# Branch weight tiles in pairs of one side, with the wait for the delta rule's norm at the second side

## The edit

The plan of the weight stream now has the branch tiles as a0 a1 b0 b1 a2 a3 b2 b3, where it had a0 b0 a1 b1 and so on. TensorE makes four column blocks of side a, then the same four of side b, and waits for `rn_o` before side b. VectorE's merges follow: four gate-times-a operations into the four `tmpA` buffers, then for each of the four column blocks gate times b and the sum. A `tmpA` buffer is written again only after the sum four column blocks earlier. The number of matmuls, merge operations and bytes of weights stays as it was.

```
+BR_TILES = 2
...
     branch = []
-    for a, b in zip(full("w_a"), full("w_b")):
-        branch += [a, b]
+    for h in range(0, NQ, BR_TILES):
+        branch += full("w_a")[h:h + BR_TILES] + full("w_b")[h:h + BR_TILES]
@@ -1929,21 +1930,23 @@
 
 
         def pe_branches(E, P, blk, R=None):
-            E.wait_ge("ret_g", blk); E.wait_ge("rn_o", (blk, 1))
+            E.wait_ge("ret_g", blk)
             if R:
-                E.wait_ge("ret_g", SB); E.wait_ge("rn_o", SB)
-            for h in range(NQ):
-                ia, ta = pe_w(E)
-                ib, tb = pe_w(E)
-                for j in range(CPT):
-                    key = (blk, "br", h * CPT + j)
-                    pe_fm(E, key + ("a",), ta, 8, WC, j, P.ORg, P.tb, ("br_a", key), ia if j == CPT - 1 else None)
-                    pe_fm(E, key + ("b",), tb, 8, WC, j, P.OGg, P.tb, ("br_b", key), ib if j == CPT - 1 else None)
-                    if R:
-                        key = (SB, "br", h * CPT + j)
-                        pe_fm(E, key + ("a",), ta, 8, WC, j, R.ORg, R.tb, ("br_a", key), ia if j == CPT - 1 else None)
-                        pe_fm(E, key + ("b",), tb, 8, WC, j, R.OGg, R.tb, ("br_b", key), ib if j == CPT - 1 else None)
-                    yield
+                E.wait_ge("ret_g", SB)
+            for h0 in range(0, NQ, BR_TILES):
+                for side in "ab":
+                    if side == "b":
+                        E.wait_ge("rn_o", (blk, 1))
+                        if R:
+                            E.wait_ge("rn_o", SB)
+                    for h in range(h0, h0 + BR_TILES):
+                        i, t = pe_w(E)
+                        for j in range(CPT):
+                            for T, who in ((P, blk),) + (((R, SB),) if R else ()):
+                                key = (who, "br", h * CPT + j)
+                                x = (T.ORg if side == "a" else T.OGg)
+                                pe_fm(E, key + (side,), t, 8, WC, j, x, T.tb, ("br_" + side, key), i if j == CPT - 1 else None)
+                            yield
 
         def dve_branches(E, P, blk, R=None):
             E.wait_ge("gate", (blk, "ga", 7)); E.wait_ge("gate", (blk, "gb", 7))
@@ -1951,25 +1954,34 @@
                 for b in range(NS - 3, NS):
                     E.wait_ge(f"s_ret_out{b % 3}", b)
                 E.wait_ge("s_og", NS - 1)
-            for c in range(8):
-                dve_merge(E, P, (blk, "br", c), c)
-                if R:
-                    dve_merge(E, R, (SB, "br", c), c)
-                yield
-
-        def dve_merge(E, P, key, c):
-            r = c % 2
+            both = ((P, blk),) + (((R, SB),) if R else ())
+            n = BR_TILES * CPT
+            for c0 in range(0, 8, n):
+                for c in range(c0, c0 + n):
+                    for T, who in both:
+                        dve_merge_a(E, T, (who, "br", c), c)
+                    yield
+                for c in range(c0, c0 + n):
+                    for T, who in both:
+                        dve_merge_b(E, T, (who, "br", c), c)
+                    yield
+
+        def dve_merge_a(E, P, key, c):
+            if c >= 4:
+                E.wait_ge("br", key[:2] + (c - 4,))
             E.wait_ge("mm", key + ("a",))
-            E.e.scalar_tensor_tensor(out=P.tmpA[r][:], in0=P.GA[:, c * P.tb:(c + 1) * P.tb], scalar=1.0, in1=pb(K.bank(key + ("a",)), P.tb),
+            E.e.scalar_tensor_tensor(out=P.tmpA[c % 4][:], in0=P.GA[:, c * P.tb:(c + 1) * P.tb], scalar=1.0, in1=pb(K.bank(key + ("a",)), P.tb),
                                      op0=ALU.add, op1=ALU.mult).then_inc(*K.to("br_a", key))
+
+        def dve_merge_b(E, P, key, c):
             E.wait_ge("mm", key + ("b",))
-            E.e.scalar_tensor_tensor(out=P.tmpB[r][:], in0=P.GB[:, c * P.tb:(c + 1) * P.tb], scalar=1.0, in1=pb(K.bank(key + ("b",)), P.tb),
+            E.e.scalar_tensor_tensor(out=P.tmpB[c % 2][:], in0=P.GB[:, c * P.tb:(c + 1) * P.tb], scalar=1.0, in1=pb(K.bank(key + ("b",)), P.tb),
                                      op0=ALU.add, op1=ALU.mult).then_inc(*K.to("br_b", key))
             E.wait_ge("br_a", key); E.wait_ge("br_b", key)
-            E.e.tensor_tensor(out=P.MF[:, c * P.tb:(c + 1) * P.tb], in0=P.tmpA[r][:], in1=P.tmpB[r][:], op=ALU.add).then_inc(*K.to("br", key))
+            E.e.tensor_tensor(out=P.MF[:, c * P.tb:(c + 1) * P.tb], in0=P.tmpA[c % 4][:], in1=P.tmpB[c % 2][:], op=ALU.add).then_inc(*K.to("br", key))
 
         def act_branches(E, P, blk):
-            yield from range(8)
+            yield from range(16)
```

## What the kernel has to compute

```
y_a = (silu(rg) * groupnorm(o_r) * ret_gn_g) @ w_branch_a      # retention side, "a"
o_g = rmsnorm(o_g, gdn_norm_g) * silu(z)
y_b = o_g.reshape(b, t, GDN_V) @ w_branch_b                    # delta-rule side, "b"
merged = sigmoid(ga) * y_a + sigmoid(gb) * y_b
x = x + merged @ w_out
x = x + cross_attn(rmsnorm(x, norm_x_g), mk, mv, w_xq, w_xo)
x = x + swiglu(rmsnorm(x, norm_ffn_g), w_gate, w_up, w_down)
```

## Where the time went without the edit

| | before |
|---|---|
| two timed runs | 2968.3 and 3111.1 us (median 3039.7) |
| profiled execution, its time / its span | 2949.9 / 2948.1 us |
| TensorE matmul busy | 2125.1 us (72%) |
| VectorE busy | 1714.4 us (58%) |
| ScalarE busy | 1308.6 us (44%) |
| granted TensorE clock, mean of a core | 0.832 to 0.846 |
| DMA, mean rate | 184 GB/s |
| chain that ended last | TensorE 43%, VectorE 21%, DMA 15%, issue 10%, ScalarE 8% |

### One profiled run, no edit

The page is one execution under the profiler, slowest core; times in us unless marked ns, Lnnn a source line. Parts: engine busy times, 40 slices in busy tenths (PEclk is TensorE's granted clock), DMA queues, the critical chain, the costliest instruction groups (busy, mean ns, idle before and its releaser), DMA issues.

```text
span 2948.1 us, 57253 instructions; the slowest of 8 cores (2914.4 to 2948.1 us)
## 1 busy us (share of the span) xinstructions
PE 2125.1 (72%) x19157; PEld 1755.4 (60%) x19157; DVE 1714.4 (58%) x3570; ACT 1308.6 (44%) x3007; POOL 153.0 (5%) x281
## 2 busy tenths in 40 slices
PE   3755565676687869677867887776877696778677
PEld 2544444555475758555756666665756585657566
DVE  1535554754456766686567656766667656765632
ACT  2334564344432644275435554365336443654321
POOL 1100000000000000010001000000001000100000
PEclk8876665787797989788978778988988897889799
DMA  9996898397974716583558435772668165835445
GB/s 187 201 222 146 184 207 192 106 222 166 155 235 146 243 60 224 189 298 102 185 188 267 150 124 196 235 234 77 209 214 280 58 224 179 287 100 177 163 141 176
DMA packets 147402, 541.92 MB, mean 184 GB/s; under 512 B 18944, under 2 KB 21200, under 8 KB 146240
## 3 DMA queue, kind: packets, MB, share of 16 engines
q1 hardware_dynamic: 117648, 412.06, 42.6%
q0 software_dynamic: 29472, 126.19, 20.4%
HBM read 541.78 MB, written 75.83 MB: 209 GB/s over the span
## 4 chain that ended last, share of the span: by engine, by line
PE 43%; DVE 21%; DMA 15%; issue 10%; ACT 8%; DVEq 1%; SPq 0%; POOL 0%; ACTq 0%; POOLq 0%
PE PS L425 22%; DMA wslot<-scr 5%; PE PS L434 5%; PE PS L2043 4%; DMA wslot<-w_in 2%; DVE tmpA_p L1313 2%; DMA XF_p<-sgdn 2%; DMA scr<-wslot 2%; PE PS L832 1%; DVE hnT_p L409 1%; PE PS L1572 1%; DMA WB_p<-cmv 1%; PE PS L1573 1%; ACT xn_p L385 1%; DMA mkp<-OG_p 1%
## 5 line engine op out<-in xcount | busy, mean ns | idle before, releaser
L425 PE MATMUL PS<-hnT_p,wslot 128*128 128x256 bf16 x7424 | 966.9, 294 | 144.4 <-DVE hnT_p L409 48.4
L425 PEld LDWEIGHTS PS<-hnT_p,wslot 128*128 128x128 bf16 x7424 | 767.5, 105 | 300.9 <-issue 165.1
L1313 DVE SCALAR_TENSOR_TENSOR tmpA_p<-CIN_p,CF,tmpA_p 128x256 f32<-128x256 f32 x576 | 278.9, 484 | 62.5 <-DVE tmpA_p L1313 1.9
L2152 DVE TENSOR_TENSOR FA_p<-tmpA_p,PS 128x256 bf16<-128x256 f32 x176 | 72.8, 417 | 178.8 <-PE PS L425 111.8
L2043 PE MATMUL PS<-wslot,FA_p 128*128 128x256 bf16 x1408 | 163.5, 273 | 12.1 <-DVE FA_p L2152 6.5
L1572 PE MATMUL PS<-WA_p,WB_p 128*128 128x128 bf16 (+1 forms) x512 | 107.2, 266 | 74.7 <-ACT WA_p L1676 35.4
L2043 PEld LDWEIGHTS PS<-wslot,FA_p 128*128 128x128 bf16 x1408 | 135.9, 98 | 30.6 <-issue 15.3
L434 PE MATMUL PS<-wslot,FA_p 128*128 128x256 bf16 x1024 | 130.0, 280 | 18.9 <-DVE FA_p L1927 10.9
L417 PE MATMUL PS<-CB,xn_p 128*128 128x128 bf16 x400 | 40.1, 278 | 135.4 <-DVE xn_p L400 135.3
L2097 ACT ACTIVATE tmpA_p<-PS 128x256 f32<-128x256 f32 x176 | 66.8, 384 | 139.0 <-PE PS L425 137.1
L1261 ACT ACTIVATE QKVB_p<-tmpA_p 128x256 bf16<-128x256 f32 x192 | 80.0, 417 | 102.7 <-DVE tmpA_p L1313 101.0
(11 more groups left out here) (433 smaller groups left out, 4450.7 us busy)
## 6 DMA issues: line engine op xcount, KB each, us to landing
wslot<-scr SPq DMA_DIRECT2D x652, 512.0 KB, 4.9
wslot<-w_in POOLq DMA_DIRECT2D x36, 512.0 KB, 15.4
scr<-wslot SPq DMA_DIRECT2D x36, 512.0 KB, 12.0
XF_p<-cmk POOLq DMA_DIRECT2D x16, 1024.0 KB, 6.8
wslot<-scr SPq DMA_DIRECT2D x32, 384.0 KB, 5.5
ORX_p<-xp POOLq DMA_DIRECT2D x8, 1024.0 KB, 7.0
XF_p<-xp POOLq DMA_DIRECT2D x8, 1024.0 KB, 7.0
yp<-XF_p POOLq DMA_DIRECT2D x8, 1024.0 KB, 8.8
```

The lines of the kernel that those rows point to most:

```text
L425: ins = E.e.matmul(pb(b, ntok), lhsT=wv(t, k, ncols, j * 128, 128), rhs=src[:, k * ntok:(k + 1) * ntok], start=(k == 0), stop=(k == nk - 1))
L1313: E.e.scalar_tensor_tensor(out=CACC[r][:], in0=CIN[cc % 8][:, i:i + TB], scalar=cw[:, i * 24 + cc:i * 24 + cc + 1], in1=CACC[r][:], op0=AL ...
L2152: E.e.tensor_tensor(out=P.FA[:, c * P.tb:(c + 1) * P.tb], in0=P.tmpA[c % 4][:], in1=pb(K.bank(key), P.tb), op=ALU.mult).then_inc(*K.to("ff ...
```

## A guess before measuring

VectorE's merges were to set the end of the branches. Seven blocks at some 5.9 us, 41 us, came off the profiled 2949.9 us; with an allowance for runs without a profile, 2915 us, range 2885 to 2975 us.

## Timing with the edit

The edit saved 0.9% of the run time.

The changed kernel took 2926.9 us (median of 15 runs) against 2953.7 us before (median of 14): 0.991 of the time before, with a 95% interval of 0.9883 to 0.9938. That is 27 us less. The forecast took 41 us off the profiled execution's 2949.9 us, added some 6 us for runs without a profile, and so came to 2915 us, in a range of 2885 to 2975 us. In some executions of either kernel the cores of one die or of both show a lower granted clock and the time is up to 6% longer; these count in the medians, but not in the ratio and its interval.

A forecast was written before the change was run, and what follows sets the result against it.

The forecast's parts named there:

- The cause: In front of the branch projections: TensorE idles 51.5 us in 8 waits for the norm; retention side's work moves ahead of it.
- both parts that were forecast: Branch projections: four groups run in the idle gap, taking the slow starts; 12 groups left, 10.5 us, where 16 took 16.8.
- At the slow pace they need 6.8 us, so they nearly fill the gap: TensorE's gap before the norm arrives: four groups at 1.7 us need 6.8 us, against 6.49 us idle.
- VectorE then sets the end, 5.9 us a block: End of the branches: 24 merges of 0.42 us after the next block's normed rows, ending near 2481.5 instead of 2487.4.
- Four accumulators a side fit the eight banks, so no new wait: PSUM in the branch projections: four accumulators a side fit the eight banks, so no new wait was seen.
- The first block's share may be lost: Path after the first block: it waits for weight tiles, 37.73 us at one place, so that block's gain may not count.
- 41 us against 27: Whole kernel: 7 of eight blocks at some 5.9 us give 41 us off the profiled execution's 2949.9 us.
- The way to the other side: TensorE clock after the norm: all 12 groups stay at 1.7 us, 3.6 us more in each of eight blocks, 2979 us.

## Review

### Why the prediction was right, and where it was off

**The cause: right.** The forecast said that TensorE stood idle some 6.4 us a block in front of the branch projections for the delta rule's norm, and that side a's work, which needs only the retention output, would fill that. It did: TensorE's wait for the norm fell from 51.5 to 15.8 us (in one block it waits 3.5 us for a merge instead, see below), and the branch stages from 187.3 to 149.7 us in the sum of eight blocks. With the wait put back in front of side a and all else of the change kept, the kernel took 1.0009 of the time before (interval 0.9975 to 1.0043), while the change takes 0.991. So the work in front of the moved wait is the cause, and the new order of tiles and merges gains nothing without it. The order does set how much work that is: with one tile a side, two groups of eight matmuls in front of the wait instead of four, 0.9969 was left.

**What the gain is made of: both parts that were forecast.** Before, TensorE's first groups of matmuls behind the wait of 6.4 us ran at half pace, 1.7 us from start to start, and the later ones 0.87 us. The forecast had this slow start moving into the idle time. In a control, the old kernel repeated its first group in the gap, with the results overwritten, and its real work stayed behind the wait. With four such useless groups the branches took 171.4 us and the kernel 0.996 of the time before; with six, 167.9 us. So of the 37.6 us, keeping TensorE busy gives 15.9 us (19.4 with six groups), and that the work is useful gives the other 21.7 (18.2). The first part holds some 2.5 us that are not pace, because the first real matmul also follows the norm sooner, by 0.15 us instead of 0.46. In the changed kernel itself the slow starts behind the wait cost 4.0 us in seven blocks where they had cost 15.1. The granted clock of one block before the change shows the slow start, in the idle time and over the matmuls behind it (PEclk, the number in front of the last two):

```profile
core 3: us, PE busy (x) PEld busy (x) DVE busy (x) ACT busy (x) POOL busy (x), PEclk, DMA share, GB/s
2463.00:2469.50 6.50, 0.02 (x1) 0.02 (x1) 5.01 (x5) 5.08 (x8) 0.00 (x0) 0.50 0.61 199
2469.50:2486.40 16.90, 16.89 (x133) 14.13 (x134) 10.22 (x24) 0.21 (x1) 0.00 (x0) 0.84 0.54 175
```

The Trainium skill, "TensorE: Matmul & The Clock Gate", section "What's actually happening", says that the default state is the throttled one and that activity releases it. The trace agrees: 0.50 was granted in the idle 6.5 us and 0.84 over the 16.9 us of matmuls behind it.

**"At the slow pace they need 6.8 us, so they nearly fill the gap": wrong in size.** The norm's own 16 matmuls run just before, and side a follows them with no pause, so part or all of it is already at full pace: 3.66 and 4.86 us for the four groups in two blocks. That left waits of 3.27 and 1.72 us there, and 15.8 us in all. In the block with the wait of 3.27 us the groups behind it started slowly again, the first four 5.08 us instead of 3.66, and so it was in 19 of the 56 blocks without sample tokens (seven blocks on eight cores). The forecast had all groups behind the wait at full pace.

**"VectorE then sets the end, 5.9 us a block": right in two blocks of three.** In the 37 blocks with no slow start behind the wait the branches took 17.3 to 17.6 us, some 5.7 us less than the mean of 23.0 before. In one of them VectorE's merges waited for TensorE once, for 0.21 us. In the 19 others they took 18.7 to 20.5 us, because TensorE still held the merges up (in one block twice, 0.45 us each), and the mean gain of the seven blocks is 5.1 us. With two more useless groups in the rest of the gap the typical block shortened from 17.3 to 17.1 us, and in the one looked at no merge waited for a matmul: VectorE's 24 operations, 9.7 us behind the next block's normed rows, are the floor.

**"Four accumulators a side fit the eight banks, so no new wait": wrong for one block.** In the block in which the sample tokens ride along, side a makes four groups for the prompt and four for the samples and holds all eight PSUM banks. Side b then waited 3.48 us for VectorE, which makes the norm and the next block's rows first; the norm's output had been there 2.7 us earlier. That block gained 1.8 us instead of 5.9. With one tile a side, and so half as many accumulators held, it took 23.7 us instead of 24.4, and side b waited for the norm alone.

**"The first block's share may be lost": wrong.** Block 0 gained 5.2 us, and the stretch behind it, with its 37.8 us wait for a weight tile, took 327.0 us against 326.5 before (medians of the cores). Weight tiles that arrive late there didn't take the gain back.

**41 us against 27.** The forecast took seven blocks at 5.9 us, 41 us. The branch stages gave 37.6 us and, in a second profiled execution, 38.0. That this is near is partly luck: the block with the sample tokens paid little and the others 5.1 us each instead of 5.9, but the first block, which the forecast left out, paid too. What came after made it 27 us, and the runs explain that only in part. Averaged over the eight cores, the span of the profiled execution fell by 30.8 us. The stretches between the branches took back 4.8 us (1.7 in the second profiled execution), and the stretch ahead of the first block's norm 1.8 us. But that last stretch took 10.7 us longer in the second profiled execution of the same kernel than in the first, so differences of this size come by chance, and a few us that are given back can't be told from it. The choice of the slowest core doesn't explain the loss. It stood 13 us above the median of the eight before (2948.1 against 2935.0 us) as well as after (2916.8 against 2903.8), both times a core that ran part of its work at a granted clock of 0.81. Measured a second time, the change gave 0.9894 of 2962.4 us, 31 us on the slowest core and 34 us on the average core.

**The way to the other side.** All 12 groups behind the norm staying slow would have cost 3.6 us a block against before. It didn't happen: the worst of the 56 blocks lost 2.9 us to a slow start, where twelve slow groups would stand some 10 us over their full pace.

### What to carry to other kernels

When an engine waits at the head of a stage for the last of several inputs, sort the stage so that what needs only the early inputs comes first, and move the wait to the first use of the late one; then check who owns the next limit (here VectorE's merges, 0.2 us away) and how many accumulators the early work holds while nobody drains them. The wait of 6.4 us in front of TensorE cost twice here, the idle time and the slow matmuls behind it. A control with as many useless matmuls in the gap tells the two apart: it put 15.9 us on keeping busy and 21.7 us on the work. Such a control should be read over all blocks and cores, as one block in three still began slowly in it.

### What the runs showed of the hardware that was not expected

```profile
core 4: us, PE busy (x) PEld busy (x) DVE busy (x) ACT busy (x) POOL busy (x), PEclk, DMA share, GB/s
1410.00:1455.00 45.00, 44.39 (x366) 36.38 (x365) 23.44 (x46) 19.38 (x39) 0.00 (x0) 0.81 0.66 209
...
core 5: us, PE busy (x) PEld busy (x) DVE busy (x) ACT busy (x) POOL busy (x), PEclk, DMA share, GB/s
1410.00:1455.00 45.00, 44.95 (x372) 37.65 (x370) 24.02 (x52) 13.38 (x28) 1.63 (x3) 0.81 0.65 208
...
core 6: us, PE busy (x) PEld busy (x) DVE busy (x) ACT busy (x) POOL busy (x), PEclk, DMA share, GB/s
1410.00:1455.00 45.00, 41.83 (x425) 37.11 (x423) 29.30 (x61) 21.86 (x47) 1.63 (x3) 1.00 0.69 227
```

In 45 us core 4 started 366 matmuls where core 6 started 425. In the profile after this struck cores 4 and 5 in two blocks, and the stage that it fell into took 300 and 307 us on them against 293 to 296 on the others the first time. The profile before had one such stretch, on cores 2 and 3. Five of the six other profiled executions had at least one and the sixth, with four useless groups in the gap, had none; it always took both cores of a pair, and once both pairs of a die together. Most lasted about 160 us, the shortest 17 us and the longest some 300. The Trainium skill, "TensorE: Matmul & The Clock Gate", section "Seeing it yourself", describes a peak-current limiter at 13/16 of the clock that takes the whole die. The level agrees (0.81), the reach doesn't: here it took cores 4 and 5 and left core 6 of the same die at 1.00 in the same 45 us. Since the kernel's time is that of the slowest core, two such stretches on one pair are enough to move it by several us with no change in the program. What sets them off isn't shown.
